# Block three's latent stage as a pass of the run before it, its products packed over heads, with key rounds, index units, sum copies and some low parts placed anew

### Which function is being tuned?

```python
def hybrid_mixer(u, pos, topk, w_in, q_norm_g, w_uq, kv_norm_g, w_ukv, w_o):
    c_q, c_kv, k_r, q_s, k_s, v_s, q_i, k_i, w_i = jnp.split(u @ w_in, splits, axis=-1)
    q = (rmsnorm_3(c_q, q_norm_g) @ w_uq).reshape(b, tp, 8, 96)
    q_mla = jnp.concatenate([q[..., :64], rope(q[..., 64:], pos)], axis=-1)
    kv = (rmsnorm_3(c_kv, kv_norm_g) @ w_ukv).reshape(b, tp, 8, 128)
    k_rope = rope(k_r[:, :, None, :], pos)          # 32 wide, one for all heads
    k_mla = jnp.concatenate([kv[..., :64], broadcast(k_rope)], axis=-1)
    o_mla = causal_block_attention(q_mla, k_mla, kv[..., 64:])
    # indexed attention: per query block, score = sum over 8 index heads of
    # w_i * relu(q_i . k_i), masked; the 128 best keys of each row are attended
    o_dsa = indexed_sparse_attention(rope(q_s), rope(k_s), v_s, rope(q_i), rope(k_i), w_i, 128)
    return jnp.concatenate([o_mla, o_dsa], axis=-1) @ w_o
```

### What was edited?

`stage_latent` goes and the pass `Latent` comes, in the same block as the mixing and the values. Its q products take the 64 plain columns of two heads together (4 products of two steps) and the 32 rotated columns of four heads together (2 products), where each head had one of 96 columns before; k products take two heads each. Two turns and two rotations then serve all heads' queries. The results are copied apart by ScalarE; the shared rotated key is copied to the heads by VectorE instead of ScalarE. Rounds of the best-key search are fewer after tiles 12 to 16, and the rest stand between the rotations of `Latent` and at its end. Index units 12 to 15 follow one tile each, and one score span stands ahead of the tile's turn. The values use banks 6 and 7 instead of 3 and 4. In attention ScalarE copies a unit's sums before the exponentials, not after. In the recurrence VectorE makes seven low parts that GpSimd made.

```diff
+    k.vector_lows.update(range(k.plan["w_mq"][0][0][0], k.plan["w_gates"][0][0][0] + 1))
...
+                    if n and lev == 2:
+                        inputs.low_by_vector(dve, n - 1)
                     if n and lev == 3:
                         take(n - 1)
                 dve.tensor_tensor(decayed[:, :], qg[:, h, :], pre[:, CTX:], ALU.mult)
...
+    def low_by_vector(self, dve, n):
+        d, i = self.tiles[n]
+        self.k.make_low(dve, d.tiles[i][0][0] + PARTED, True)
     def multiply(self, pe, n, lev, tiled):
...
-    def scores(self, pe, n):
-
+    def span_scores(self, pe, m):
+        n, lo, hi = self.spans[m]
         b, g = self.units[n]
         pe.wait_ge(*self.roped(g + 2))
-        for m in range(self.upto[n], self.upto[n + 1]):
-            _, lo, hi = self.spans[m]
-            if m:
-                pe.wait_ge(*self.rectified(m))
-            for e in range(2):
-                rows = slice(64 * e, 64 * e + 64)
-                mm = pe.matmul(self.k.bank[6 + e][:, :hi - lo], self.r[rows, 2 + g, QUERY[b]:QUERY[b] + P],
-                               self.r[rows, 1, lo:hi], start=True, stop=True)
-            mm.then_inc(self.scored.sem, 1)
+        if m:
+            pe.wait_ge(*self.rectified(m))
+        for e in range(2):
+            rows = slice(64 * e, 64 * e + 64)
+            mm = pe.matmul(self.k.bank[6 + e][:, :hi - lo], self.r[rows, 2 + g, QUERY[b]:QUERY[b] + P],
+                           self.r[rows, 1, lo:hi], start=True, stop=True)
+        mm.then_inc(self.scored.sem, 1)
     def rectify(self, act, n):
         if n >= 2:
...
-    units_after = {4: (0, 2), 5: (2, 4), 6: (4, 6), 7: (6, 8), 8: (8, 10), 9: (10, 12), 10: (12, 14), 11: (14, 16)}
-    rounds_after = {8: 4, 9: 4, 10: 2, 11: 2, 12: 3, 13: 4, 14: 4, 15: 4, 16: 4}
+    units_after = {4: (0, 2), 5: (2, 4), 6: (4, 6), 7: (6, 8), 8: (8, 10), 9: (10, 12), 10: (12, 13), 11: (13, 14),
+                   12: (14, 15), 13: (15, 16)}
+    rounds_after = {8: 4, 9: 4, 10: 2, 11: 2, 12: 2, 13: 2, 14: 2, 15: 2, 16: 2}
     def __init__(self, k, src, ready):
         self.k, self.r = k, k.a(A3_R, 17, T3)
...
                 self.selection.weights(pe)
+            spans = [m for n in self.units(s) for m in range(self.selection.upto[n], self.selection.upto[n + 1])]
+            for m in spans[:1]:
+                self.selection.span_scores(pe, m)
             if s - 1 in self.roped_tiles:
                 self.turn(pe, s - 1)
-            for n in self.units(s):
-                self.selection.scores(pe, n)
+            for m in spans[1:]:
+                self.selection.span_scores(pe, m)
             if s in widened:
                 self.norm(widened[s], Norm.widened, pe)
             if s in sums:
...
-        pe.wait_ge(*self.swapped(0))
+        pe.wait_ge(*self.selection.rectified(0))
...
                     ins.then_inc(moved.sem, 1)
+                if i >= 3:
+                    n, (b, g) = i - 3, units[i - 3]
+                    act.wait_ge(*summed(n + 1))
+                    act.activation(out[:, first_tile + g, b * P:(b + 1) * P], B[6 + n % 2][:, :P],
+                                   ACT.Copy).then_inc(kept.sem, 1)
                 if i < N:
                     n, (b, g) = i, units[i]
                     act.wait_ge(*biased(n + 1))
@@ -3415,11 +3429,6 @@
                         ins = act.activation(s, s, ACT.Exp, bias=top[:, n % 4, e:e + 1],
                                              accum_out=total[:, n % 4, e:e + 1])
                     ins.then_inc(exped.sem, 1)
-                if i >= 3:
-                    n, (b, g) = i - 3, units[i - 3]
-                    act.wait_ge(*summed(n + 1))
-                    act.activation(out[:, first_tile + g, b * P:(b + 1) * P], B[6 + n % 2][:, :P],
-                                   ACT.Copy).then_inc(kept.sem, 1)
         @block.vector
         def _(dve):
             d = k.dve_done
...
+class Latent(Pass):
+
+
+    outs = [("r", i, 0) for i in range(2)] + [("q", g, 0) for g in range(4)]
+    outs += [("k", g, c) for g in range(4) for c in range(2)] + [("v", t, 0) for t in range(len(KEYS))]
+    banks = [3, 4, 5, 0, 1, 2]
+    turns_after = {1: 0, 2: 1, 3: 2}
+    rounds_before = [1, 1, 2]
...
+        return self.k.bank[self.banks[n % 6]]
+
+    def bank_there(self, pe, n):
+
+        if n >= 6:
+            pe.wait_ge(*self.kept(n - 5))
+        elif self.banks[n] < 3:
+            self.values.evicted(pe, 0, self.banks[n])
+
+    def out(self, pe, n):
+        kind, i, c = self.outs[n]
+        b, half = self.bank(n), T3 // 2
+        self.bank_there(pe, n)
+        if kind in "rq":
+            at = 128 * i + (512 if kind == "r" else 0)
+            for j in range(2):
+                mm = pe.matmul(b[:, :], self.w_uq[:, j, at:at + 128], self.r[:, 6 + j, META:], start=j == 0,
+                               stop=j == 1)
+        elif kind == "k":
+            mm = pe.matmul(b[:, :half], self.w_k[:, 128 * i:128 * i + 128], self.r[:, 8, c * half:(c + 1) * half],
+                           start=True, stop=True)
+        else:
+            lo, hi = KEYS[i]
+            mm = pe.matmul(b[:hi - lo, :], self.r[:, 8, lo:hi], self.w_v, start=True, stop=True)
+        mm.then_inc(self.made.sem, 1)
+
+    def turn(self, pe, n):
+
+        B, half = self.k.bank, T3 // 2
+        if n:
+            pe.wait_ge(*self.kept(n))
+            pe.wait_ge(*self.swapped(1))
+            mm = pe.matmul(B[6 + n % 2][:, :], self.k.rot16, self.raw[:, n - 1, :], start=True, stop=True)
+        else:
+            for t in (3, 4):
+                self.values.evicted(pe, 0, t)
+            for c in range(2):
+                mm = pe.matmul(B[6 + c][:96, :half], self.k.rot16[64:96, :96],
+                               self.r[64:96, 0, c * half:(c + 1) * half], start=True, stop=True)
+        mm.then_inc(self.turned.sem, 1)
+
...
+    def tensor(self, pe):
+        pe.wait_ge(*self.k.dve_done(0))
+        pe.wait_ge(*self.mixing.swapped(0))
+        for n in range(len(self.outs)):
+            self.out(pe, n)
+            if n in self.turns_after:
+                self.turn(pe, self.turns_after[n])
+
+    def scalar(self, act):
+        half = T3 // 2
+        for n, (kind, i, c) in enumerate(self.outs):
+            act.wait_ge(*self.made(n + 1))
+            b = self.bank(n)
+            if kind == "r":
+                ins = act.activation(self.raw[:, i, :], b[:, :], ACT.Copy)
+            elif kind == "q":
+                for e in range(2):
+                    ins = act.activation(self.qm[:64, 2 * i + e, :], b[64 * e:64 * e + 64, :], ACT.Copy)
+            elif kind == "k":
+                for e in range(2):
+                    ins = act.activation(self.km[:64, 2 * i + e, c * half:(c + 1) * half],
+                                         b[64 * e:64 * e + 64, :half], ACT.Copy)
+            else:
+                rows = KEYS[i][1] - KEYS[i][0]
+                ins = act.activation(self.v[:rows, i, :], b[:rows, :], ACT.Copy)
+            ins.then_inc(self.kept.sem, 1)
+        for h in range(HEADS3):
+            if h % 4 == 0:
+                act.wait_ge(*self.roped(2 + h // 4))
+            act.activation(self.qm[64:96, h, :], self.raw[32 * (h % 4):32 * (h % 4) + 32, h // 4, :], ACT.Copy)
+
...
+    def rope(self, dve, n):
+        half = T3 // 2
+        tables, sin = rotations(self.k)
+        at, cols = (slice(0, 128), slice(META, T3)) if n else (slice(64, 96), slice(0, T3))
+        x = self.raw[:, n - 1, :] if n else self.r[64:96, 0, :]
+        t = self.tmp[:, n % 2, META:] if n else self.tmp[at, 0, :]
+        dve.wait_ge(*self.turned(n + 1))
+        if n == 2:
+            dve.wait_ge(*self.roped(1))
+        if n:
+            ins = dve.tensor_tensor(t, self.k.bank[6 + n % 2][:, :], sin[:, cols], ALU.mult)
+        else:
+            dve.wait_ge(*self.mixing.roped(0))
+            for c in range(2):
+                hs = slice(c * half, (c + 1) * half)
+                ins = dve.tensor_tensor(t[:, hs], self.k.bank[6 + c][64:96, :half], sin[at, hs], ALU.mult)
+        ins.then_inc(self.swapped.sem, 1)
+        dve.tensor_tensor(x, x, tables[at, 2, cols], ALU.mult).then_inc(self.cosined.sem, 1)
+        dve.wait_ge(*self.swapped(n + 1))
+        dve.wait_ge(*self.cosined(n + 1))
+        dve.tensor_tensor(x, x, t, ALU.add).then_inc(self.roped.sem, 1)
+
...
+    def vector(self, dve):
+        for n, rounds in enumerate(self.rounds_before):
+            self.mixing.selection.rounds(dve, rounds)
+            self.rope(dve, n)
+        dve.wait_ge(*self.roped(1))
+        for h in range(HEADS3):
+            dve.tensor_copy(self.km[64:96, h, :], self.r[64:96, 0, :])
+        self.mixing.selection.rounds(dve, sum(ROUNDS))
...
     values = values_three(k, lambda kk, t: src(kk, KEYS[t]), lambda dve, m: selection.rounds(dve, 5))
     k.bank_set, k.bank_turn = range(8), 0
-    run(k, before + [norm, mixing, Over(mixing), values, LoadLatent(k)])
-    stage_latent(k)
```

(35 more changed lines are left out.)

### What did one profiled run look like?

The page is one execution under the profiler, slowest core; times in us unless marked ns, Lnnn a source line. Parts: engine busy times, 40 slices in busy tenths (PEclk is TensorE's granted clock), DMA queues, the critical chain, the costliest instruction groups (busy, mean ns, idle before and its releaser), DMA issues. The chain is left out here.

```text
span 3567.3 us, 42431 instructions
## 1 busy us (share of the span) xinstructions
PE 3315.6 (93%) x17158; PEld 2636.2 (74%) x17158; DVE 1702.7 (48%) x2635; ACT 1179.1 (33%) x1919; POOL 960.9 (27%) x412
## 2 busy tenths in 40 slices
PE   6999989989999899999998877899999888899998
PEld 4877767867888688888887664278887764578887
DVE  6995576554331323355500996552211585653211
ACT  3233464234443421222322214343223224543222
POOL 0001313433444222322332010024443221024443
PEclk8999999989999999999999998999999888899999
DMA  5222515442233222334321000022232110023332
GB/s 201 97 93 83 172 62 186 150 148 77 95 97 92 79 88 94 128 133 134 121 72 58 19 18 7 1 77 95 95 109 89 54 48 27 1 66 100 95 95 89
DMA packets 91790, 315.99 MB, mean 89 GB/s; under 512 B 10822, under 2 KB 12614, under 8 KB 90314
## 3 DMA queue, kind: packets, MB, share of 16 engines
q1 hardware_dynamic: 88876, 304.74, 26.2%
q10 hardware_dynamic: 2720, 8.55, 0.6%
HBM read 311.16 MB, written 2.10 MB: 88 GB/s over the span
## 5 line engine op out<-in xcount | busy, mean ns | idle before, releaser
L265 POOL TENSOR_TENSOR terms<-streams,terms 128x1024 fp32r<-128x1024 f32 (+2 forms) x408 | 960.7, 2355 | 2586.9 <-ACT terms L253 2586.9
L523 PE MATMUL bank<-terms,terms 128*128 128x512 f32 (+2 forms) x3776 | 1407.7, 373 | 25.1 <-POOL terms L265 8.4
L524 PE MATMUL bank<-terms,terms 128*128 128x512 f32 (+2 forms) x3776 | 1402.2, 371 | 0.0
L525 PE MATMUL bank<-terms,terms 128*128 128x512 f32 (+2 forms) x3776 | 1400.6, 371 | 0.0
L253 ACT ACTIVATE terms<-streams 128x1024 fp32r<-128x1024 f32 (+1 forms) x462 | 475.5, 1029 | 1722.1 <-PE bank L525 1489.9
L523 PEld LDWEIGHTS bank<-terms,terms 128*128 128x128 f32 x3776 | 716.0, 190 | 160.0 <-issue 31.6
L525 PEld LDWEIGHTS bank<-terms,terms 128*128 128x128 f32 x3776 | 715.6, 190 | 121.6
L524 PEld LDWEIGHTS bank<-terms,terms 128*128 128x128 f32 x3776 | 716.6, 190 | 118.9
L2009 DVE TENSOR_TENSOR stage<-stage,bank 128x256 f32<-128x256 f32 (+1 forms) x84 | 51.8, 618 | 543.7 <-ACT stage L1987 543.7
L1344 DVE SCALAR_TENSOR_TENSOR arena<-arena,vec 128x512 f32<-128x512 f32 x240 | 162.5, 747 | 0.2
L1973 DVE TENSOR_TENSOR terms<-stage,terms 128x512 fp32r<-128x512 f32 (+1 forms) x66 | 114.3, 1735 | 0.0
(11 more groups left out here) (380 smaller groups left out, 3457.7 us busy)
## 6 DMA issues: line engine op xcount, KB each, us to landing
streams<-in_ffn_w SPq DMA_DIRECT2D x104, 512.0 KB, 3.5
streams<-in_w_mod SPq DMA_DIRECT2D x72, 512.0 KB, 3.5
streams<-in_w_up SPq DMA_DIRECT2D x44, 512.0 KB, 3.4
streams<-in_w_gu SPq DMA_DIRECT2D x44, 512.0 KB, 3.5
streams<-in_w_ada SPq DMA_DIRECT2D x32, 512.0 KB, 3.5
streams<-in_w_down SPq DMA_DIRECT2D x32, 512.0 KB, 3.5
streams<-in_w_v SPq DMA_DIRECT2D x24, 512.0 KB, 3.8
streams<-in_ffn_w SPq DMA_DIRECT2D x24, 384.0 KB, 3.3
```

The source lines that it names most:

```text
L265: gp.tensor_tensor(self.low(m), self.raw(n), self.high(m), ALU.subtract).then_inc(self.low_made.sem, 1)
L523: pe.matmul(out, high[:, at], x_high, start=kk == start, stop=False)
L524: pe.matmul(out, high[:, at], x_low, start=False, stop=False)
L525: mm = pe.matmul(out, low[:, at], x_high, start=False, stop=kk == kts - 1)
```

### How fast was the old version?

| what | us |
|---|---|
| median of three runs (lowest, highest) | 3578.53 (3571.78, 3580.62) |
| the profiled execution: its own time, its span | 3569.09, 3567.3 |
| TensorE busy, VectorE, ScalarE, GpSimd (us of the span) | 3315.6, 1702.7, 1179.1, 960.9 |
| recurrence, 1990 to 2230: TensorE, VectorE, GpSimd busy, of 240 | 184.3, 202.8, 24.4 |
| values, 2940 to 2963: TensorE, VectorE busy, of 23 | 23.0, 21.7 |
| first part of the latent stage, 2963 to 2992: TensorE, VectorE, ScalarE busy, of 29 | 24.8, 10.9, 9.6 |
| first instruction of VectorE in the first attention stage, start | 3011.30 |

### What was predicted before the run?

TensorE was taken to set the time, except in the latent stage (own barriers) and the recurrence (VectorE busy). Savings of 18 + 7 + 7 + 5 + 4 = 41 us from 3578.5 gave 3538 us, between 3522 and 3557.

### Faster or slower?

Change in run time: -1.1%.

The changed kernel took 3537.78 us in the median of four runs (3536.07 to 3539.65), the kernel before 3579.4 us in four (3571.78 to 3580.62); the ratio is 0.9892, with a 95% interval of 0.988 to 0.9904. That is 41.6 us less. The prediction was 3538 us. The profiled execution took 3536.07 us, its span is 3534.3 us.

A forecast was written before the change was run, and what follows sets the result against it.

The forecast's parts named there:

- Latent stage: Latent stage: packed products fall from 37 to about 22 us, ScalarE's or VectorE's chain ends it after about 28; 18 us saved.
- Mixing and values: Mixing stage and values: 7 of 12.7 us of score waits go, and 7 us from last-turn waits of 4.3 and 3.1.
- Attention: Attention: TensorE waits 10.2 us for the copy of the sums; copying before the exponentials returns half, 5 us.
- Recurrence: Recurrence: seven delays of 1.9 us beside GpSimd go, seven low parts of 1.22 us come to VectorE; 4 us saved.
- The feared way to slower: Latent stage's filled VectorE gives back all gains there, lows add 8.5 us with no delay removed: 3590 us; slower 0.01.

### Why was the prediction right in its total, and which steps missed?

The main cause of the 41.6 us is block three, in two stages of nearly the same size. From the first rotation to the end of the values the work takes 152.0 us, for 168.4 before; the latent stage takes 31.1, for 47.7. That is 33.0 us in all. Attention adds 3.9 us. With either of the two parts undone its stages grew again: by 7.5 us with the barrier ahead of the latent products, by 11.1 with the old places in the mixing stage.

**Latent stage, 18 us forecast, 16.6 measured: the mechanism held.** The forecast was that packing takes TensorE's products from 37 to 22 us, and that the later of ScalarE's and VectorE's chains then ends the stage after 28 us, with 2 us of barrier behind it. TensorE was busy 22.2 us for 38.2 before (the forecast's own counts give 34 us for before, and 36 with the shared key's turn of 2.04). The last copy ended 30.8 us after the stage began and attention's first product came 0.3 us later, so the chain was 2.8 us longer than forecast and the barrier cheaper. The forecast gave ScalarE eight more copies; it made 39 for 37, since the key's eight copies left it. ScalarE ends it: with the shared key's eight copies put back on that engine the stage took 35.4 us, and the kernel 3541.87. With nine key rounds taken out of the stage (in the kernel with the mixing stage's old places), VectorE had 13.5 us of work there instead of 27.0, and the stage still took 29.8 us. With the barrier alone put back the stage took 38.6 us and the kernel 3547.39, so 7.5 us of the gain need the products to start right behind the values. The other 9.1 us are packing and placement together; no run took these two apart. What the traces show of it is that, with a barrier in both kernels, TensorE's busy time fell from 38.2 to 25.1 us and its waits at the two ends of the stage took 3.9 us of that back.

**Mixing and values, 7 + 7 us forecast, 16.4 measured: the sum near, the parts not.** Two waits were to end, that of 4.3 us for VectorE at the last turn by moving nine key rounds back, and that of 3.1 us ahead of the values by other banks. Both did: 7.2 us. The first came back, 4.3 us, when rounds, units and spans went to their old places; the second stayed away with the new banks. The step that failed is the one that a turn set between the score spans takes 7 of the 12.7 us of score waits away; it took 3.0. In its place came what the forecast had no term for: TensorE's own time for the same instructions fell by 6.2 us, since its granted clock rose from 0.95 to 0.99 up to the last turn and from 0.86 to 1.00 in the values. With the old placement of units, spans and rounds the two stages took 163.1 us, the waits inside the mixing stage came back, and the clock was 0.95 and 0.94. All eight traces divide in this way: in the five with the new places the two stages took 152.0 to 153.7 us at a clock of 0.97 to 0.99 and then 1.00, in the three with the old ones 163.1 to 168.5 us at 0.95 and then 0.86 to 0.94. That the clock is higher where the waits are fewer is shown; that a wait makes it fall was not tried by itself.

The Trainium skill, page "TensorE: Matmul & The Clock Gate", section "What's actually happening", has the clock at one of two levels, 1.2 or 2.4 GHz, by how busy the engine has been. This case's traces agree with the two levels: whole stretches of 15 us in attention stand at 0.50 and at 1.00. How busy the engine was does not sort them: one of those at 0.50 had TensorE busy for 15.00 us.

**Attention, 5 us forecast, 3.9 measured: right on the waits, and the stage's time is part chance.** The forecast was that half of the 10.2 us of waits for the copy of the sums returns, since the exponentials start later. Those waits fell to 0.9 us, and waits for VectorE grew from 1.7 to 4.9 us (its normed rows) and from 3.7 to 5.2 (its row maxima). With the late copy put back, the time in which TensorE is not busy in attention was 19.0 us; it was 12.9 with the early one and 17.4 in the kernel before. So the order takes 4.5 to 6.1 us of waits away, and the clock (0.82 before, 0.81 after) took 0.6 back. Over all eight traces it is 12.3 to 13.2 us with the early copy and 17.4 to 19.0 with the late one. The stage itself took 126.3 to 135.0 us with the early copy and 131.9 to 134.6 with the late one, as TensorE's busy time went with the clock, so the 3.9 us of this pair of traces are no measure of the order alone. With the late copy the kernel took 3546.73 us, 8.9 more; why the rest of that came is not settled.

**Recurrence, 4 us forecast, 4.6 to 6.5 measured there, about nothing in the kernel: the step failed.** The step was that seven delays of 1.9 us go, seven low parts of 1.22 us come, and the difference (4.8 us, taken as 4) reaches the kernel's time. In the recurrence itself that held. VectorE's two-input product took 0.43 us alone and 2.34 us beside GpSimd, and its group in the recurrence fell by 13.4 us, for 8.6 us of low parts that came to VectorE. Before and then after, VectorE's groups in that stretch (line, shapes, count, busy us, mean ns, idle us):

```profile
L2376 DVE TENSOR_TENSOR arena<-arena 128x256 f32<-128x256 f32 x32 | 27.0, 845 | 2.0
```

```profile
L2377 DVE TENSOR_TENSOR arena<-arena 128x256 f32<-128x256 f32 x32 | 13.6, 424 | 1.7
...
L265 DVE TENSOR_TENSOR terms<-streams,terms 128x1024 fp32r<-128x1024 f32 x7 | 8.6, 1224 | 0.2
```

The Trainium skill, page "SBUF — State Buffer", section "Who interferes with whom", says that a VectorE instruction with two SBUF inputs contends with a GpSimd instruction that reads SBUF, and it calls the contention an exclusive lock. The trace agrees: this operation has two SBUF inputs, and the one of 2.34 us ended at 2055.11, 0.28 us after GpSimd's operation, which ran from 2051.43 to 2054.83. GpSimd's seven operations there took 2.72 to 3.40 us each, where the median of all its low parts is 2.40.

But the recurrence ended earlier, and TensorE's clock in the mLSTM stage right behind it was lower. In the five traces with the low parts on VectorE the recurrence took 190.4 to 192.3 us and the mLSTM stage 101.5 to 101.7; in the three with them on GpSimd it was 196.9 to 197.0 us and 92.9, 96.1 and 99.2. On average that is 5.2 us won and 5.6 us lost. The recurrence, the gates and the mLSTM stage together took 353.3 to 354.9 us in the five (354.6 on average), and 351.5, 354.8 and 357.8 in the three (354.7). The kernel with the low parts back on GpSimd took 3539.06 us, 1.3 us above the changed one, within the scatter. Why the clock falls there, whether by the seven low parts or by the moment at which the stage begins, is not settled.

**The sum, 41 us forecast, 41.6 measured: near by luck.** Between the first trace of the kernel before and the one after, the five terms came to 35.1 us: 16.6 for the latent stage, 16.4 for mixing and values, 3.9 for attention, and 1.8 lost from the recurrence to the end of the mLSTM stage. The rest of the program took 2.1 us more, which makes the 33.0 us by which these spans differ. The medians differ by 8.6 us more, since the median before lies 10 us above the execution that was profiled. A second trace of the kernel before, of an execution of 3577.67 us, had 6.3 us of the 8.5 us between the two in the mLSTM stage, at a clock of 0.89 for 0.96; between that trace and the one after, the spans differ by 41.5 us. So the forecast's total was met because 6.2 us of clock in block three, which it had no term for, stood in for score waits that stayed, and because the median before stands for executions some 10 us longer than the traced one, which no term of the forecast was about.

The feared way to slower, VectorE filled by rounds and copies in the latent stage, did not come: its work there ended 2.5 us ahead of ScalarE's, and with nine rounds fewer in it the stage was only 1.3 us shorter.

### What carries over to other kernels?

When products are packed so that TensorE needs fewer of them, look at once at the engine that has to take the results apart: here ScalarE made 39 copies for 37 before, at 0.39 to 0.63 us each, while TensorE's work fell by 16 us, and it ended the stage 7 us after TensorE's last product. Look at TensorE's clock where its waits are: in one stretch 10.2 us of waits went and 6.2 us of clock went with them, though that the one caused the other was not tried by itself. And judge a gain in one stage by the kernel's time, not by that stage: of 5 us won in the recurrence nothing was left behind the mLSTM stage, whatever the reason.

### What did the runs show of the hardware that was not expected?

The granted clock can stay at its lower level for 15 us while TensorE is busy all the time. Attention's stretches after, from its start:

```profile
2982.60:2997.60 15.00, 13.47 (x66) 7.44 (x68) 9.82 (x33) 9.31 (x37) 0.00 (x0) 0.50 0.01 2
...
3027.60:3042.60 15.00, 11.65 (x134) 8.56 (x132) 7.54 (x19) 9.52 (x25) 0.00 (x0) 1.00 0.01 1
...
3057.60:3072.60 15.00, 15.00 (x59) 9.12 (x58) 6.86 (x19) 6.32 (x24) 0.00 (x0) 0.50 0.00 1
```

The last one is busy for 15.00 of 15 us at 0.50 (1.2 GHz), the middle one only for 11.65 at 1.00 (2.4 GHz). Here a high busy share is no sign of a high clock. Untouched stages are otherwise very steady: from the mLSTM stage to the first turn of block three all eight traces took 490.7 to 491.0 us. In the mixing stage and the values, too, the clock went with the placement in every trace (0.97 to 0.99 and 1.00, against 0.95 and 0.86 to 0.94). What scatters is the mLSTM stage with the low parts on GpSimd (92.9 to 99.2 us) and attention with the early copy (126.3 us at a clock of 0.84, 130.7 and 130.8 at 0.81, 134.0 at 0.79, 135.0 at 0.78). The code of each of these two stages is the same in all of its traces; the time goes with the clock.
